# Expert seats by token tile, and a scatter in four row strips of TensorE

### What does this kernel compute?

```python
def moe_ffn(x, w_router, router_bias, w_gate, w_up, w_down, ws_gate, ws_up, ws_down):
    ...  # e_idx: the 8 experts of each token, w: their gates
    def expert_block(args):
        tok, gate, e = args
        xb = x_pad[tok]
        h = jax.nn.silu(xb @ w_gate[e]) * (xb @ w_up[e])
        return (h @ w_down[e]) * gate[:, None]

    ys = lax.map(expert_block, (row_tok.reshape(NB, RB), row_gate.reshape(NB, RB), blk_expert))
    routed = jax.ops.segment_sum(ys.reshape(NB * RB, D), row_tok, num_segments=T + 1)[:T]
    shared = (jax.nn.silu(xt @ ws_gate) * (xt @ ws_up)) @ ws_down
    return (routed + shared).astype(x.dtype).reshape(B, S, D)
```

### What does the change do?

An expert's 64 seats become 32 for each of the two token tiles: the rank of a token counts within its tile, and `seat_of` holds the seat numbers 0 to 31 at the tile's own seats and a number that no rank has at the other's. So a strip of 32 seats holds one expert's tokens of one tile, and the scatter of a pair becomes sixteen matmuls, each from one strip of 32 rows (two experts, two tiles), in two rounds of eight; between the rounds stands a gather, or the transposes of h where there is none. In a round the four strips write four different banks, and the two rounds swap the halves of the width. The rank matmuls go from five to two, and the windows are counted in steps of 32 tokens of one tile.

```diff
--- before.py
+++ after.py
@@ -29,7 +29,8 @@
 E_N, FF, TOPG = 64, 256, 4
 PAIRS = E_N // 2
 QUADS = E_N // 4
-CAP = 64
+SEATS = 32
+CAP = NT * SEATS
 RING = 4
 SLOT = 2 * KD * FF + (FF // P) * D
 CH = KD * 512
@@ -38,6 +39,7 @@
 LN_EPS, RMS_EPS = 1e-5, 1e-6
 NEG = -1e30
 HIDE = -3e38
+OTHER_TILE = 1e6
 
 
 C_Q, C_KC, C_VC, C_KS, C_VS, C_KW, C_VW, C_GATE, C_CQ, C_CKV, C_KR = (
@@ -166,6 +168,7 @@
         krope = sb("krope", [P, NT, ROPE_D])
         nwin_i = sb("nwin_i", [P, 1], I32)
         gate_of = sb("gate_of", [P, 2])
+        seat_of = sb("seat_of", [P, NT, CAP])
 
 
         scratch = ring[:, 2:4, :].rearrange("p a n -> p (a n)")
@@ -313,7 +316,7 @@
 
         L = [dict((n, sem(f"{n}_{l}")) for n in (
             "gu_in0", "gu_in1", "gu_in2", "gu_in3", "dn_in0", "dn_in1", "dn_in2", "dn_in3", "sel_ready", "selg_ready", "xg_full", "xg_even", "xg_odd", "sel0_full", "sel0_copied",
-            "ht_full", "ht_copied", "gu_full", "silu_done", "h_ready", "y_full", "y_part", "y_split", "selT_ready", "window_done", "rank_moved"))
+            "ht_full", "ht_copied", "gu_full", "silu_done", "h_ready", "y_full", "y_part", "y_split", "selT_ready", "window_done", "rank_moved", "strips_done"))
              for l in range(2)]
 
         def value(stage):
@@ -880,11 +883,9 @@
                     w = open_work((l, "rank"))
                     pe.wait_ge(picked_ready, l + 1)
                     before, ones = con("before"), con("ones")
-                    mm(w[:, 0:64], before, picked[:, 0, :], start=True, stop=True)
-                    mm(w[:, 64:128], ones, picked[:, 0, :], start=True, stop=False)
-                    mm(w[:, 64:128], before, picked[:, 1, :], start=False, stop=True)
-                    mm(w[:, 128:192], ones, picked[:, 0, :], start=True, stop=False)
-                    close_work(mm(w[:, 128:192], ones, picked[:, 1, :], start=False, stop=True), (l, "rank"))
+                    both = picked.rearrange("p t e -> p (t e)")
+                    mm(w[:, 0:128], before, both, start=True, stop=True)
+                    close_work(mm(w[:, 128:256], ones, both, start=True, stop=True), (l, "rank"))
 
                 def residual(t):
 
@@ -1000,6 +1001,17 @@
                                          part[:, n * 512:(n + 1) * 512], start=False, stop=False, skip_group_check=True)
                     return ins
 
+                def scatter_strips(turn, buf):
+
+                    for part in (yh, yl):
+                        for b in range(2):
+                            n = (turn + b) % 2
+                            for t in range(NT):
+                                seats = slice(b * CAP + t * SEATS, b * CAP + (t + 1) * SEATS)
+                                ins = mm(bank[4 + 2 * t + n][:, :], selT[seats, buf, t * P:(t + 1) * P],
+                                   part[seats, n * 512:(n + 1) * 512], start=False, stop=False, skip_group_check=True)
+                    return ins
+
                 def start(w):
 
                     quad = w * QUADS
@@ -1028,11 +1040,21 @@
                     slots = ((3, quad + 1), (0, quad + 2)) if half else ((1, quad + 1), (2, quad + 1))
                     if not (first and j == 0):
                         gate_up(quad, slots, buf, half)
+                    if not (first and j == 0):
+
+                        pe.wait_ge(S["selT_ready"], at)
+                        pe.wait_ge(S["y_split"], at * 2)
+                        scatter_strips(0, 1 - half).then_inc(S["strips_done"], 1)
                     if ahead:
                         gather_ahead(quad + 1, 2 * half)
-                    if not (first and j == 0):
-                        scatter(at - 1, 1 - half)
-                    ins = turn_h(at)
+                        if not (first and j == 0):
+                            pe.wait_ge(S["strips_done"], w * (PAIRS - 1) + (o * 4 + j))
+                            scatter_strips(1, 1 - half)
+                        ins = turn_h(at)
+                    else:
+                        ins = turn_h(at)
+                        pe.wait_ge(S["strips_done"], w * (PAIRS - 1) + (o * 4 + j))
+                        scatter_strips(1, 1 - half)
                     if not (last and j == 3):
                         pe.wait_ge(S["selg_ready"], at + 2)
                         ins = turn_sel()
@@ -1435,7 +1457,10 @@
                         take((0, "xT", 1, kh), xT[:, 4 * kh:4 * kh + 4, P:T], lambda w: w[:, :].rearrange("p (k n) -> p k n", k=4))
                     dve.wait_ge(ident_in, 16)
                     dve.tensor_copy(identb[:, :], ident)
+                    link(dve.memset(seat_of[:, :, :], OTHER_TILE))
                     dve.wait_ge(table_in, 16)
+                    for t in range(NT):
+                        dve.tensor_copy(seat_of[:, t, t * SEATS:(t + 1) * SEATS], con("iota")[:, 0:SEATS])
                     for t in range(NT):
                         stage = (0, "proj", 0, t)
                         free(rope(heads(qr[:, t, :], 8), heads(full(stage)[:, :], 8), rope64[:, t], 8, HD), stage)
@@ -1673,17 +1698,17 @@
 
                 def count_windows():
 
-                    free(dve.tensor_reduce(nwin_f[:, 0:1], w[:, 128:192], AX.X, ALU.max), (l, "rank"))
+                    free(dve.tensor_reduce(nwin_f[:, 0:1], w[:, 128:256], AX.X, ALU.max), (l, "rank"))
                     copied((l, "rank"))
-                    link(ts(nwin_f[:, 1:2], nwin_f[:, 0:1], float(CAP), 1.0, ALU.is_gt, ALU.add))
-                    link(stt(nwin_f[:, 2:3], nwin_f[:, 0:1], 2.0 * CAP, nwin_f[:, 1:2], ALU.is_gt, ALU.add))
-                    link(stt(nwin_i[:, :], nwin_f[:, 0:1], 3.0 * CAP, nwin_f[:, 2:3], ALU.is_gt, ALU.add))
+                    link(ts(nwin_f[:, 1:2], nwin_f[:, 0:1], float(SEATS), 1.0, ALU.is_gt, ALU.add))
+                    link(stt(nwin_f[:, 2:3], nwin_f[:, 0:1], 2.0 * SEATS, nwin_f[:, 1:2], ALU.is_gt, ALU.add))
+                    link(stt(nwin_i[:, :], nwin_f[:, 0:1], 3.0 * SEATS, nwin_f[:, 2:3], ALU.is_gt, ALU.add))
                     dve.engine_nop().then_inc(routed, 1)
 
                 def make_sel(quad):
 
                     shape = [P, NT, 4, CAP]
-                    iota = con("iota").unsqueeze(1).unsqueeze(1).broadcast_to(shape)
+                    iota = seat_of[:, :, :].unsqueeze(2).broadcast_to(shape)
                     tt(sel[:, :, :].rearrange("p t (b c) -> p t b c", b=4), iota,
                        rank[:, :, bass.ds(quad * 4, 4)].unsqueeze(3).broadcast_to(shape), ALU.is_equal).then_inc(S["sel_ready"], 1)
 
@@ -1737,7 +1762,7 @@
 
                 def next_window(w):
 
-                    ts(rank, rank, -float(CAP), None, ALU.add).then_inc(S["rank_moved"], 1)
+                    ts(rank, rank, -float(SEATS), None, ALU.add).then_inc(S["rank_moved"], 1)
                     dve.wait_ge(S["rank_moved"], w + 1)
 
                     dve.wait_ge(S["selg_ready"], (w + 1) * PAIRS)
```

### What does the profiler show before the change?

How to read it: one execution, slowest core, us unless ns; L and a number is a source line. 1 busy time by engine, 2 the same in 40 slices (tenths; PEclk the granted TensorE clock), 3 DMA queues, 4 the chain that set the end, 5 groups by cost and what they waited for, 6 DMA issues and landing times.

```text
span 1359.1 us, 17423 instructions
## 1 busy us (share of the span) xinstructions
PE 1305.8 (96%) x6534; PEld 685.4 (50%) x6534; DVE 405.3 (30%) x873; ACT 285.7 (21%) x714; POOL 24.7 (2%) x38
## 2 busy tenths in 40 slices
PE   7987999999999999999979999999999999999995
PEld 3555574455445545544434557544544554454452
DVE  1565461222222222222241535322222222222213
ACT  0143321112212211221110333121211212122111
POOL 1100000000000000000001000000000000000000
PEclk9998999999999999999989999999999999999998
DMA  8830267999999999999775305599999999999992
GB/s 335 266 112 10 86 255 293 398 415 417 419 418 417 418 418 418 416 418 419 305 309 182 137 31 217 210 364 414 416 418 418 416 418 418 418 417 419 418 417 102
DMA packets 83385, 449.00 MB, mean 330 GB/s; under 512 B 7024, under 2 KB 7152, under 8 KB 50064
## 3 DMA queue, kind: packets, MB, share of 16 engines
q1 hardware_dynamic: 73936, 411.94, 74.5%
q0 software_dynamic: 9408, 36.47, 7.7%
HBM read 447.34 MB, written 1.05 MB: 330 GB/s over the span
## 4 chain that ended last, share of the span: by engine, by line
PE 91%; DVE 4%; DMA 2%; ACT 2%; issue 1%; ACTq 0%; DVEq 0%; POOLq 0%
PE bank L977 32%; PE bank L988 17%; PE bank L939 10%; PE bank L535 9%; PE bank L999 9%; PE bank L854 4%; DMA mring<-in_l_w_qkv_dram 1%; PE bank L559 1%; PE bank L585 1%; PE bank L1052 1%; PE bank L964 1%; PE bank L957 1%; PE bank L546 1%; DMA mring<-in_l_w_in_dram 1%; ACT ring L1103 1%
## 5 line engine op out<-in xcount | busy, mean ns | idle before, releaser
L988 PE MATMUL bank<-ring,pt_sb 128*64 128x512 f32 x1024 | 233.9, 598 | 3.9 <-ACT pt_sb L1257 2.8
L977 PE MATMUL bank<-ring,xT 128*64 128x512 f32 x1024 | 225.7, 592 | 1.9 <-issue 1.9
L977 PE MATMUL bank<-ring,xg 128*64 128x512 f32 x1024 | 225.2, 592 | 0.0
L977 PEld LDWEIGHTS bank<-ring,xT 128*64 128x64 f32 x1024 | 81.8, 137 | 138.9 <-issue 138.9
L977 PEld LDWEIGHTS bank<-ring,xg 128*64 128x64 f32 x1024 | 74.8, 137 | 144.9 <-issue 144.9
L1701 DVE SCALAR_TENSOR_TENSOR mix<-bank,gate_of,mix 128x256 f32<-128x256 f32 x64 | 30.9, 484 | 383.7 <-ACT mix L1249 383.7
L939 PE MATMUL bank<-sel,xh 128*128 128x256 f32 x512 | 139.6, 306 | 1.0 <-ACT xg L1244 0.5
L535 PE MATMUL bank<-mring,xT 128*128 128x512 f32 (+1 forms) x320 | 135.7, 582 | 4.1 <-DMA mring<-in_l_w_in_dram 1.7
L988 PEld LDWEIGHTS bank<-ring,pt_sb 128*64 128x64 f32 x1024 | 71.8, 136 | 120.7 <-issue 116.4
L1716 DVE TENSOR_TENSOR yl<-bank,yh 128x512 fp32r<-128x512 f32 x128 | 88.5, 691 | 132.2 <-ACT yh L1263 132.2
L939 PE MATMUL bank<-sel,xl 128*128 128x256 f32 x512 | 127.2, 282 | 0.0
(11 more groups left out here) (220 smaller groups left out, 928.2 us busy)
## 6 DMA issues: line engine op xcount, KB each, us to landing
ring<-in_l_exp_gate_dram SPq DMA_DIRECT2D x128, 1024.0 KB, 11.2
ring<-in_l_exp_up_dram SPq DMA_DIRECT2D x128, 1024.0 KB, 13.6
ring<-in_l_exp_down_dram SPq DMA_DIRECT2D x128, 1024.0 KB, 12.7
mring<-in_l_w_qkv_dram POOLq DMA_DIRECT2D x6, 2048.0 KB, 10.1
mring<-in_l_w_out_dram POOLq DMA_DIRECT2D x4, 2048.0 KB, 8.6
mring<-in_l_w_in_dram POOLq DMA_DIRECT2D x3, 2048.0 KB, 15.3
ring<-in_l_sh_gate_dram SPq DMA_DIRECT2D x2, 1024.0 KB, 4.9
ring<-in_l_sh_up_dram SPq DMA_DIRECT2D x2, 1024.0 KB, 7.7
```

What stands on the lines that cost most here:

```text
L977: ins = mm(bank[1][b * CAP:(b + 1) * CAP, :], xg[buf][:, k, c:c + CAP], wgu(s)[:, :, k, :], start=(k == 0), stop=(k == KD - 1))
L988: ins = mm(s_bank[n][b * CAP:(b + 1) * CAP, :], comb[:, buf, j * P + b * CAP:j * P + (b + 1) * CAP], wd(s)[:, j, n * 512:(n + 1) * 512], s ...
```

### How fast was the old version?

| | before |
|---|---|
| median of 3 runs | 1362.12 us (1357.46 to 1362.27) |
| the profiled execution's own time | 1360.88 us |
| its span in the trace | 1359.1 us |
| PE busy | 1305.8 us, 96% of the span |
| DVE, ACT busy | 405.3 us (30%), 285.7 us (21%) |
| mean granted TensorE clock | 0.989 of full speed |
| moved by DMA | 449.00 MB, 330 GB/s over the span |
| the scatter, yh and yl, L999 | 512 matmuls, 101.3 and 101.2 us busy |

### Faster or slower?

| | before | after |
|---|---|---|
| median of 9 runs | 1362.12 us (1357.46 to 1365.15) | 1354.44 us (1350.6 to 1356.08) |
| the profiled execution: time, span | 1360.88 us, 1359.1 us | 1350.6 us, 1348.7 us |
| PE busy | 1305.8 us | 1284.7 us |
| the scatter of a pair | 8 matmuls, 1.86 us | 16 matmuls, 1.35 us |
| first gate/up to last down, layer 0, layer 1 | 477.85, 477.85 us | 473.84, 474.55 us |

A forecast was written before the change was run, and what follows sets the result against it. Weight transfers were taken as already the slower side, hidden by the ring's initial lead. About 4 us of lead per layer, 1 us for last scatters and rank step, 1 to 2 us for the queue: 10 us, so 1352 us, range 1343 to 1372.

The forecast's parts named there:

- the transfers cap the gain: Expert pairs: weight transfers need 15.09 us a pair, TensorE 14.90 us, so most of TensorE's saving turns into waits for weights.
- the scatter takes 1.1 to 1.4 us instead of 1.86: Scatter of each of 64 pairs: saves 0.5 to 0.7 us a pair, 32 to 45 us if TensorE alone counted.
- the lead that its weights have left: Last pair's gate/up: weights landed near 1325.9, TensorE began at 1330.62; at most 4.7 us, about 4 us counted per layer.
- the queue of transfers fills earlier: Weight-transfer queue: an earlier filled queue gives 1 to 2 us.
- the last scatters and the rank step give 1 us: Last scatters and shorter rank step: 1 us together.
- a saving of only 0.2 us a pair would give nearly the same: Expert pairs: even a scatter saving of 0.2 us a pair would give nearly the forecast time.
- The case for a slower kernel: Scatter: sixteen weight loads of 189 ns don't overlap, 3.0 us a scatter, 1436 us; any slowdown over 0.5% had chance 0.19.
- a tile might send more than 32 tokens to one expert: Expert loop: a layer would run its 32 pairs again, 477 us more; called less likely than the non-overlapping loads.

### Why was the prediction right, and which of its terms were not?

The main cause: the scatter in strips takes 0.37 us off TensorE's work on each of the 62 expert pairs that carry it, 22.9 us in all, but the weight transfers were already the slower side, at 417 to 418 GB/s, and let only 7.7 us through (1362.12 to 1354.44 us). Runs from both sides show it. With the down weights half loaded, so that the transfers are out of the way, the same change took the kernel from 1361.34 to 1336.01 us, 25.3 us. And with the full loads, leaving out the scatter's strips altogether took it only to 1352.59 us, while TensorE waited 66.0 us for weights. That it is the strips, and not the other parts of the change, a third run shows: with the scatter put back as eight matmuls over 128 rows, but the new seats and the shorter rank step kept, the kernel took 1360.08 us, ratio 0.9999 (0.9982 to 1.0016).

The forecast was 1352 us in a range of 1343 to 1372 us, faster by 10 us; measured 1354.44 us, faster by 7.7 us. The mechanism was right; that the sum came so near was in part luck, as one term was 5.4 us too large and others some 2 us too small. Point by point:

- That the transfers cap the gain, since a pair needs 15.09 us of them and 14.90 us of TensorE: right. (The 14.90 us stand; both times that they were taken from, 1003.94 and 1242.29 us, are starts of gate/up groups.) In the changed kernel TensorE first runs pairs of 14.5 us, catches up with the transfers a little past the middle of a layer (after 17 or 18 of its 32 pairs), and then does 15.07 us a pair. The mean rate that the profile gives for the memory, and a busy share of 96% for TensorE, were no contradiction: both sides were full, and the one that was slower by 1% hid behind a lead that the ring had at the start. The Trainium skill, page "DMA: Bandwidth & Descriptors", section "Specifications", puts the ceiling of a core's transfer fabric at 435 GB/s; the 417 to 418 GB/s in the 150 us stretches of the four kernels traced with full loads, whether TensorE waited or not, agree with a ceiling in that region.
- That the scatter takes 1.1 to 1.4 us instead of 1.86, the changes between strips and full array included, and saves 0.5 to 0.7 us a pair, 32 to 45 us in all: too large. The sixteen matmuls alone take 1.35 us (0.51 us less), but the gather got 0.08 us and the transposes 0.06 us longer, so 1.49 us stand for 1.86, 0.37 us a pair and 23 us in all. Only the 0.08 us go with the strips: without any strip matmul the transposes were as long. As the transfers cap it, the miss cost the forecast nothing.
- That the last gate/up, begun at 1330.62 us in layer 1, can come forward by the lead that its weights have left, up to 4.7 us in a layer, 4 us being counted: this term failed. The last block of up landed at 1328.8 us, not at 1325.9. The 5 us between it and the last of down were right, but the end was set too early: it was worked out from bytes over the full rate, 1330.9 us, while the transfers tail off (119 GB/s from 1331 to 1332 us) and the last block landed at 1333.8 us. The lead left was 1.8 us in layer 1 and 0.8 us in layer 0.
- That the queue of transfers fills earlier, as the first pairs free their slots sooner, for 1 to 2 us over both layers: too small, and shown for one layer only. Counted from the layer's first gate/up, the last up block landed 2.5 us earlier in layer 0 (464.7 against 467.2 us) and 0.8 us earlier in layer 1 (465.4 against 466.2 us), 3.3 us together. In layer 0 the traces put it down to TensorE's shorter pairs: with the scatter put back in the old form the block landed at 467.1 us, as before, and with the pairs' scatter left out at 465.4 us. In layer 1 it isn't shown: the old form landed it at 465.5 us too. The rate from 230 to 245 us, 418 against 374 GB/s, proves nothing by itself, as it was 412 GB/s with the old form of the scatter.
- That the last scatters and the rank step give 1 us: from the last gate/up to the last down it was 9.13 instead of 9.87 us, so 0.7 us in each layer; without any strips it was 9.14 us, so faster strips would shorten this no further. The rank step gave next to nothing: from its first matmul to the first gate/up of layer 0 it was 8.57 us instead of 8.65.

The sum that the trace gives is 1.8 + 0.8 for the lead, 3.3 for the queue and 2 x 0.74 for the tails, 7.4 us, against 7.3 us between the first gate/up and the last down of the two layers and 7.7 us in the medians. The forecast's 10 us was 8 of lead, where 2.6 were left, and 2 to 3 of the rest, where 4.8 came. Of TensorE's 22.9 us the other 15.6 us became waits. That a saving of only 0.2 us a pair would give nearly the same, no run tests.

- The case for a slower kernel, that the sixteen weight loads would not overlap (1436 us), didn't come. The weight loads of after (timeline of PEld, the engine's weight loads):

```profile
1000.87 0.19 PEld L1011 LDWEIGHTS bank<-yh,selT 32*128 32x128 f32 x4 [0.81 <-issue]
1000.98 0.20 PEld L1011 LDWEIGHTS bank<-yl,selT 32*128 32x128 f32 x4
```

Four loads, one for each strip, all lie within 0.19 us, the time of a single one before (189 ns), and the next four follow 0.11 us later. The Trainium skill, page "TensorE: Matmul & The Clock Gate", section "Part 3: Packing small matmuls — row/col tiling", says that work in different row groups overlaps, and gives 3.07 times the speed for four strips at 512 columns; this trace agrees on the overlap. Its gain is 2.8, and that number counts here: sixteen matmuls at the old spacing of 0.233 us would take 3.7 us, and took 1.35. Its companion "TensorEngine Tiling (Array Packing)", section "Tiling Modes", has a change of tiling mode drain the engine; the 0.08 us between the gather and the strips agree with a small price for that, but no row shows the drain itself, and from gate/up to the strips nothing was added: 6.97 us from the start of gate/up to what follows it, with the strips next and with the gather next.
- That a tile might send more than 32 tokens to one expert and repeat a layer's pairs: it didn't happen with these inputs.

Left open: why four strips take 0.34 us where one full-array matmul takes 0.233 us; why the last up block of layer 1 landed earlier in one kernel with the old scatter too. No run separates these.

### What carries over to other kernels?

Where an engine and the transfers are both near 100% busy, work out each side's time for one step of the loop. A saving on one side counts only until the other side's time is reached, plus the lead that the ring still has; what goes beyond comes back as waits. Here the transfers (15.07 us a pair) were already slower than TensorE (14.90 us), so only the lead, its quicker start and the stretch behind the last load were to be had. How much lead the ring still has at the end is read from the landing of the last block that the engine waits for, issue time plus its own time to landing, not from the mean rate. To lower the time of these pairs further the bytes must fall, not TensorE's work alone: without any strip matmuls the changed kernel gained nothing clear, with half of the down loads it took 18.4 us less.

### What did the runs show of the hardware?

- Four matmuls of 32 rows in four strips, into four different banks, run beside each other, and so do their weight loads: 0.33 to 0.34 us for four with 512 columns, where one over 128 rows came every 0.233 us.
- Strips behind a gather (full-array matmuls with 256 columns) began 0.08 to 0.09 us later than a full-array matmul did there; behind gate/up (loads of 128 x 64) they began as soon. From the strips back to the full array no price shows.
- The weight stream ran at 417 to 418 GB/s in the 150 us stretches of the four kernels with full loads, whether TensorE had idle time or not; blocks took longer from issue to landing as TensorE got faster (the down loads 12.7, 17.0 and 18.9 us in the median before, after and without the strips), with no gain in rate.
